# Two of eight w_ada loads summed by TensorE, x loaded first and turned by scaled diagonals, and one more slot in phase two

## The chip, the cores and the metric

The kernel runs on the 8 cores of one Trainium2 chip. Each core computes 64 of the 512 output positions, and for that it works on all positions up to its own, padded at the front to 512. Nothing is exchanged between cores. The metric is the device time of the slowest core, in microseconds (us). Five engines take part: TensorE (PE), VectorE (DVE), ScalarE (ACT), GpSimd (POOL) and SyncE (SP), which issues most DMAs.

## The reference, cut to what matters

Only the first lines of a layer are touched by the change. From the condition vector `c` a projection gives shift, scale and gate of both halves; the input is normalised, scaled and shifted, and projected.

```python
cond = jax.nn.silu(c)                                      # (1, 2048)
mod = jnp.einsum("bd,de->be", cond, w_ada[l]) + b_ada[l]   # w_ada: 2048 x 12288 float32
sh_m, sc_m, ga_m, sh_f, sc_f, ga_f = jnp.split(mod, 6, axis=-1)
h = modulate(rms_norm(x, norm_mix_pre[l]), sh_m, sc_m)     # h * (1 + scale) + shift
y = hybrid_mixer(h, w_in[l], ...)                          # attention heads and delta-rule heads
x = x + ga_m[:, None, :] * rms_norm(y, norm_mix_post[l])
h = modulate(rms_norm(x, norm_ffn_pre[l]), sh_f, sc_f)
y = conv_ffn(h, w_up[l], ...)                              # and the second residual
```

## The kernel before, in words

All weights are float32. For a product in full precision each weight tile is split into a high part (ScalarE, `w_hi`) and a low part (VectorE, `w_lo`), the activations into `x_hi` and `x_lo`, and TensorE makes three products. Every engine's order is written out by hand; semaphores tie them together. Loads of w_ada and w_in share eleven slots of 1 MB (three `raw`, four `raw_early`, four in `kv`), filled in the order of `MIX_LOADS` by SP, in order; `MIX_SLOT` says which slot a load takes, and SP waits until that slot's last user is through. The `kv` tiles hold x first, so a load into them waits until x is turned (`xt_done`).

**Start.** SP loads the constants, b_ada and c, then w_ada. ScalarE issues the four loads of x (1 MB each) from its own queue, squares and sums each block, takes the roots of all four, scales a block and has TensorE transpose it (`turn_x`, four groups of four 128 x 128 transposes), each group copied to `xnT` by ScalarE. GpSimd issues nine small loads of rows (`rows_in2`), the mask, and five broadcast loads of head biases and gains (`hb`, `gain_rows`), then the 24 narrow columns of w_in (`fab_raw`).

**Phase A** has four quarters. For a quarter, the shift and scale of 512 features are needed: w_ada's two blocks of 512 columns, in eight loads of 256 rows. VectorE multiplies each row block by its element of `cond` and adds it to an accumulator (`ada`, L1578 and L1580, two steps per load, 128 x 1024), sixteen steps in all. TensorE then sums the accumulator over the partitions with eight matmuls of one column (`ada_sums`, L639), VectorE adds the bias into `mod` (L1555) and makes `s_mix` (`mods`). With these ScalarE scales and VectorE shifts four feature blocks of `xnT` (L1599), ScalarE and GpSimd split them, and TensorE makes the products of the first six w_in loads (`first_part`, three parts per quarter, L692 to L703). VectorE's list `A_ORDER` weaves the w_ada steps of the next quarter between shifts and low parts.

**Phase two**, from the first convolution step (L1682), takes w_in loads 6 to 17 for two value heads, a group of queries of each kind and more; then come the delta-rule steps, the attention, the output projection and the channel mixer.

## Time and profile before

| | us |
|---|---|
| median of 3 runs | 1348.41 |
| lowest, highest | 1348.31, 1355.63 |
| the profiled execution's own time | 1355.32 |
| its span, on core 3, the slowest | 1353.3 |
| spans of the other cores | 1340.3 to 1351.7 |
| TensorE, VectorE, ScalarE, GpSimd busy | 1126.4, 1041.5, 681.7, 228.4 |

The span runs from the first to the last instruction of a core; the device time lies about 2 us above the span of the slowest core. A busy share is a mean over stages that have different limits, so the stages are to be read one by one.

### The profile page before, as it was taken

The numbers are of one execution on the slowest core, as the hardware profiler recorded it, in microseconds if no ns is written. First come the engines' busy times: TensorE is split into PE (matmuls) and PEld (weight loads), VectorE is DVE, ScalarE is ACT, GpSimd is POOL, SyncE is SP. The second block draws the span as 40 slices with busy tenths as digits, with TensorE's granted clock in tenths as the row PEclk, the third lists the DMA queues.
The fourth block names the chain that finished last, engine by engine and source line by source line (L and its number), as shares of the span: only waits on it lengthen the run. The fifth ranks groups of instructions, "written<-read, shape, count | busy, mean of one in ns | idle before, by whom it ended". The sixth has DMA issues, their size and how long they took to land. (4 is left out here: it accounts for less than half of the span.)

```text
span 1353.3 us, 14621 instructions; the slowest of 8 cores (1340.3 to 1353.3 us)
## 1 busy us (share of the span) xinstructions
PE 1126.4 (83%) x5438; PEld 835.1 (62%) x5438; DVE 1041.5 (77%) x1323; ACT 681.7 (50%) x864; POOL 228.4 (17%) x154
## 2 busy tenths in 40 slices
PE   0476669798989898899888977997998989797976
PEld 0365557677867777787776765655555555554553
DVE  0578868867886866767847767587899999989896
ACT  2622226646445363422223113586776777676766
POOL 2011110021312213134211000000121222222210
PEclk9876779899999999999989888997998999999988
DMA  9898952736565554657567986899999999999991
GB/s 219 265 273 273 297 155 76 201 114 215 166 203 148 187 186 142 203 148 205 175 197 248 285 270 206 255 311 325 321 336 327 331 324 329 335 334 327 324 357 69
DMA packets 149254, 326.82 MB, mean 241 GB/s; under 512 B 6098, under 2 KB 61570, under 8 KB 142974
## 3 DMA queue, kind: packets, MB, share of 16 engines
q1 hardware_dynamic: 146560, 316.06, 72.9%
q0 software_dynamic: 2016, 5.60, 2.6%
q10 hardware_dynamic: 608, 4.23, 0.9%
q8 instruction: 43, 0.70, 0.2%
q14 instruction: 27, 0.22, 0.1%
HBM read 325.31 MB, written 0.56 MB: 241 GB/s over the span
## 5 line engine op out<-in xcount | busy, mean ns | idle before, releaser
L1075 ACT ACTIVATE w_hi<-raw 128x1024 fp32r<-128x1024 f32 x164 | 169.2, 1053 | 151.9 <-DMA raw<-w_in 125.7
L1540 DVE TENSOR_TENSOR w_lo<-raw,w_hi 128x1024 fp32r<-128x1024 f32 x160 | 205.7, 1300 | 40.7 <-ACT w_hi L1075 39.9
L1540 DVE TENSOR_TENSOR w_lo<-raw_ffn,w_hi 128x1024 fp32r<-128x1024 f32 x159 | 213.2, 1365 | 16.7 <-ACT w_hi L1075 15.7
L1075 ACT ACTIVATE w_hi<-raw_ffn 128x1024 fp32r<-128x1024 f32 x176 | 183.9, 1057 | 68.3 <-PE acc L1033 26.7
L591 PE MATMUL acc<-x_hi,w_hi 128*128 128x512 f32 x416 | 173.9, 418 | 10.3 <-DVE w_lo L1540 9.9
L593 PE MATMUL acc<-x_lo,w_hi 128*128 128x512 f32 x416 | 173.1, 416 | 0.0
L595 PE MATMUL acc<-x_hi,w_lo 128*128 128x512 f32 x416 | 170.7, 410 | 0.0
L1580 DVE SCALAR_TENSOR_TENSOR ada_one<-raw,cond,ada_one 128x1024 f32<-128x1024 f32 x97 | 130.1, 1342 | 25.4 <-DMA raw<-w_ada 22.6
L1049 PE MATMUL G<-w_hi,hid 128*128 128x512 f32 x176 | 81.3, 462 | 26.7 <-DVE w_lo L1540 23.0
L1500 POOL TENSOR_TENSOR work<-work,cst 128x512 f32<-128x512 f32 x48 | 74.2, 1553 | 165.3 <-PE G L621 108.4
L591 PEld LDWEIGHTS acc<-x_hi,w_hi 128*128 128x128 f32 x416 | 81.9, 197 | 29.1 <-issue 13.4
L595 PEld LDWEIGHTS acc<-x_hi,w_lo 128*128 128x128 f32 x416 | 81.5, 196 | 15.1
L593 PEld LDWEIGHTS acc<-x_lo,w_hi 128*128 128x128 f32 x416 | 81.9, 197 | 14.2 <-issue 0.5
L1528 POOL TENSOR_TENSOR w_lo<-raw_ffn,w_hi 128x1024 fp32r<-128x1024 f32 x17 | 43.4, 2555 | 241.3 <-ACT w_hi L1075 241.3
L1031 PE MATMUL acc<-w_hi,h_hi 128*66 128x512 f32 x176 | 71.6, 407 | 11.4 <-DVE w_lo L1540 8.7
L1050 PE MATMUL G<-w_lo,hid 128*128 128x512 f32 x176 | 76.1, 433 | 0.0
L1225 ACT ACTIVATE work<-G 128x512 f32<-128x512 f32 x40 | 23.8, 595 | 99.9 <-PE G L572 99.9
L621 PE MATMUL G<-work 128*128 128x128 f32 x432 | 58.0, 277 | 15.9 <-POOL work L1508 12.1
L1032 PE MATMUL acc<-w_lo,h_hi 128*66 128x512 f32 x176 | 70.5, 401 | 0.0
L1843 DVE TENSOR_TENSOR work<-work,G 128x256 f32<-128x256 f32 x40 | 16.8, 419 | 69.8 <-PE G L829 69.7
L1033 PE MATMUL acc<-w_hi,h_lo 128*66 128x512 f32 x176 | 70.3, 399 | 0.0
L1049 PEld LDWEIGHTS G<-w_hi,hid 128*128 128x128 f32 x176 | 36.5, 207 | 54.0 <-DVE w_lo L1540 39.3
(372 smaller groups left out, 2337.5 us busy)
## 6 DMA issues: line engine op xcount, KB each, us to landing
raw<-w_ada SPq DMA_DIRECT2D x62, 1024.0 KB, 6.1
raw_ffn<-w_up SPq DMA_DIRECT2D x52, 1024.0 KB, 22.0
raw<-w_in SPq DMA_DIRECT2D x49, 1024.0 KB, 6.9
raw_ffn<-w_down SPq DMA_DIRECT2D x26, 1024.0 KB, 24.1
raw<-w_up SPq DMA_DIRECT2D x20, 1024.0 KB, 21.8
kv<-w_ada SPq DMA_DIRECT2D x32, 512.0 KB, 11.0
raw<-w_ada SPq DMA_DIRECT2D x24, 512.0 KB, 11.2
raw_ffn<-w_out SPq DMA_DIRECT2D x10, 1024.0 KB, 17.6
```

What stands on the lines that cost most here:

```text
L591: mm(acc[u % 2][:, :], hi[:, c], xs(x_hi, k), start=k == 0, stop=False)
L593: mm(acc[u % 2][:, :], hi[:, c], xs(x_lo, k), start=False, stop=False)
L595: last = mm(acc[u % 2][:, :], lo[:, c], xs(x_hi, k), start=False, stop=k == KB - 1)
L1031: mm(dst, xt(h2_hi, k), hi, start=k == 0, stop=False)
L1032: mm(dst, xt(h2_hi, k), lo, start=False, stop=False)
L1033: last = mm(dst, xt(h2_lo, k), hi, start=False, stop=k == KB - 1)
L1049: mm(G[q][:, :], lhs, part_at(w_hi, part)[:, c], start=p == 0 and kk == 0, stop=False)
L1050: last = mm(G[q][:, :], lhs, part_at(w_lo, part)[:, c], start=False, stop=p == NB - 1 and kk == 4 * n - 1)
L1075: A(part_at(w_hi, part), src_of(part), ACT.Copy).then_inc(S["hi_ready"], 1)
L1500: TT(heads(Upb[l % 2]), heads(Up_t), over_heads(cs(C_MU + P * (l + 1))), ALU.mult).then_inc(S["upb_ready"], 1)
L1540: TT(part_at(w_lo, part), src_of(part), part_at(w_hi, part).bitcast(F32), ALU.subtract)\
L1580: ins = STT(total, src, cond[:, k:k + 1], total, ALU.mult, ALU.add)
```

## The change

**TensorE sums two loads.** Of each quarter's eight w_ada loads, VectorE leaves out number 4 and 5 (`ADA_PE`). TensorE takes their blocks as stationary operand and the column of `cond` as moving operand: for each of eight output columns four matmuls of one column, 32 in all (`ada_columns`), ahead of the sums. VectorE adds both results and the bias, one add more. The slots of these loads are free when TensorE is through (`ada_cols`), and SP and, ahead of the first split, ScalarE wait for it.

**x first.** The four x loads move from ScalarE's queue to SP's, ahead of w_ada. Of the constants only 264 columns are loaded at once; the masks follow behind the first seven w_ada loads (`cst_masks`). Blocks are no longer scaled by ScalarE: VectorE makes a diagonal of the reciprocal roots (`diagonal`), and `turn_x` multiplies the block by it, which turns and scales at once. The diagonals of blocks 1 to 3 stand in VectorE's list between the first w_ada steps.

**GpSimd's queue.** The five broadcast loads move from the start to behind the fourth `x_lo` block of the first quarter.

**A fifth slot.** For the first ten loads behind phase A slot 9 stays in the ring, so five slots take turns instead of four.

```diff
+ADA_PE = (4, 5)
...
-A_ORDER = [("ada", n) for n in range(8)]
+A_ORDER = [("diag", 1), ("ada", 0), ("diag", 2), ("ada", 1), ("diag", 3)] + [("ada", n) for n in range(2, 8)]
...
+A_ORDER = [x for x in A_ORDER if x[0] != "ada" or x[1] % 8 not in ADA_PE]
...
-    _free = (0, 1, 2, 7, 8, 9, 10) if _at < N_PHASE_A else (0, 1, 2, 10) if _at < N_KV_SLOT_END else (0, 1, 2)
+    _free = (0, 1, 2, 7, 8, 9, 10) if _at < N_PHASE_A else (0, 1, 2, 9, 10) if _at < N_PHASE_A + 10 else (0, 1, 2, 10) if _at < N_KV_SLOT_END else (0, 1, 2)
...
-    elif _at < N_PHASE_A + 4:
+    elif _at < N_PHASE_A + 5:
...
-                    if before == "ada":
-                        sp.wait_ge(S["ada_step"], 2 * m + 2)
+                    if before == "ada" and on_pe(m):
+                        sp.wait_ge(S["ada_cols"], m // 8 + 1)
+                    elif before == "ada":
+                        sp.wait_ge(S["ada_step"], ada_steps_to(m))
...
-            sp.dma_start(cst[:, :], consts).then_inc(S["cst_in"], 16)
+            sp.dma_start(cst[:, 0:C_INC], consts[:, 0:C_INC]).then_inc(S["cst_in"], 16)
...
+            for b in range(4):
+                sp.dma_start(x_tok[b], xw[b * P:(b + 1) * P, :]).then_inc(S[f"x_in{b}"], 16)
             for at in range(len(MIX_LOADS)):
                 mix_load(at)
+                if at == N_RAW + N_EARLY - 1:
+                    sp.dma_start(cst[:, C_INC:N_CONST], consts[:, C_INC:N_CONST]).then_inc(S["cst_masks"], 16)
...
+            def ada_columns(g):
+
+                loads = [8 * g + n for n in ADA_PE]
+                for n in loads:
+                    pe.wait_ge(*mix_landed(MIX_AT["ada", n]))
+                blocks = [(n, kk) for n in loads for kk in range(2)]
+                for c in range(8):
+                    for n, kk in blocks:
+                        k, col = n % 8 * 2 + kk, kk * 1024 + c * P
+                        last = mm(nb[:, 64 + c:65 + c], mix_place(MIX_AT["ada", n])[:, col:col + P], cond[:, k:k + 1],
+                                  start=(n, kk) == blocks[0], stop=(n, kk) == blocks[-1])
+                last.then_inc(S["ada_cols"], 1)
...
-                    pe.wait_ge(S["ada_step"], 16 * (ada_n + 1))
+                    if ada_n < N_FIRST:
+                        ada_columns(ada_n)
+                    pe.wait_ge(S["ada_step"], ada_steps_to(8 * ada_n + 7))
...
             def turn_x(b):
-                pe.wait_ge(S["x_scaled"], b + 1)
+                pe.wait_ge(S["x_diag"], b + 1)
                 for k4 in range(4):
...
-                    turn(G[2 + idx % 2], x_tok[b][:, k4 * 512:(k4 + 1) * 512]).then_inc(S["xt_done"], 1)
+                    for h in range(GRP):
+                        last = mm(G[2 + idx % 2][:, h * P:(h + 1) * P], x_tok[b][:, (4 * k4 + h) * P:(4 * k4 + h + 1) * P],
+                                  x_diag[b], start=True, stop=True)
+                    last.then_inc(S["xt_done"], 1)
...
-            for b in range(4):
-                act.dma_start(x_tok[b], xw[b * P:(b + 1) * P, :]).then_inc(S[f"x_in{b}"], 16)
...
+            def x_copies(b):
+
+                for k4 in range(4):
+                    act.wait_ge(S["xt_done"], 4 * b + k4 + 1)
+                    A(xn_at(b, k4), G[2 + k4 % 2][:, :].rearrange("p (k t) -> p k t", k=4), ACT.Copy)\
+                        .then_inc(S["xn_ready"], 1)
...
             for b in range(4):
                 act.wait_ge(S[f"x_in{b}"], 16)
                 ch(A(junk0, x_tok[b], ACT.Square, accum_out=st[:, b:b + 1]))
-            ch(rsqrt(st[:, 4:8], st[:, 0:4], 1.0 / D))
-            for b in range(4):
-                A(x_tok[b], x_tok[b], ACT.Copy, scale=st[:, 4 + b:5 + b]).then_inc(S["x_scaled"], 1)
-                for k4 in range(4):
-                    idx = 4 * b + k4
-                    act.wait_ge(S["xt_done"], idx + 1)
-                    A(xnT[:, :].rearrange("p (k t) -> p k t", k=KB)[:, 4 * k4:4 * k4 + 4, b * P:(b + 1) * P],
-                      G[2 + idx % 2][:, :].rearrange("p (k t) -> p k t", k=4), ACT.Copy).then_inc(S["xn_ready"], 1)
+                A(st[:, 4 + b:5 + b], st[:, b:b + 1], ACT.Sqrt, scale=1.0 / D, bias=eps).then_inc(S["x_root"], 1)
+                if b:
+                    x_copies(b - 1)
...
-            for k, name in enumerate(("fox_forget_bias", "gdn_dt_bias", "gdn_A_log")):
-                pool.dma_start(hb[:, k * NH:(k + 1) * NH], I[name].to_broadcast([P, NH])).then_inc(S["small_in"], 16)
-            for k, name in enumerate(("fox_out_norm", "gdn_out_norm")):
-                pool.dma_start(gain_rows[:, k * HD:(k + 1) * HD], I[name].to_broadcast([P, HD])).then_inc(S["small_in"], 16)
...
+                if k == 3:
+                    for i, name in enumerate(("fox_forget_bias", "gdn_dt_bias", "gdn_A_log")):
+                        pool.dma_start(hb[:, i * NH:(i + 1) * NH], I[name].to_broadcast([P, NH])).then_inc(S["small_in"], 16)
+                    for i, name in enumerate(("fox_out_norm", "gdn_out_norm")):
+                        pool.dma_start(gain_rows[:, i * HD:(i + 1) * HD], I[name].to_broadcast([P, HD]))\
+                            .then_inc(S["small_in"], 16)
...
-                    TT(two(mod[:, 0:96]), nb[:, 0:8].rearrange("p (s c) -> p s c", c=4), two(vec[:, V_BADA:V_BADA + 96]),
-                       ALU.add).then_inc(S["ada_taken"], 1)
+                    bias = two(vec[:, V_BADA:V_BADA + 96])
+                    if taken < N_FIRST:
+                        ch(TT(two(mod[:, 0:96]), nb[:, 64:72].rearrange("p (s c) -> p s c", c=4), bias, ALU.add))
+                        bias = two(mod[:, 0:96])
+                    TT(two(mod[:, 0:96]), nb[:, 0:8].rearrange("p (s c) -> p s c", c=4), bias, ALU.add)\
+                        .then_inc(S["ada_taken"], 1)
...
+            def diagonal(b):
+
+                v.wait_ge(S["x_root"], b + 1)
+                ch(nc.vector.reciprocal(st[:, 4 + b:5 + b], st[:, 4 + b:5 + b]))
+                TS(x_diag[b], ident, st[:, 4 + b:5 + b], None, ALU.mult).then_inc(S["x_diag"], 1)
+
...
-                if kind == "ada":
+                if kind == "diag":
+                    diagonal(n)
+                elif kind == "ada":
                     run(ada(n, n + 1), 2)
```

On TensorE, at the end of the turn of x, the rows before are these (`G<-cst,kv` is a transpose, `nb<-cst,ada_one` a sum, `G<-x_hi,fab_hi` the first product of the quarter):

```order
33 L572 MATMUL G<-cst,kv 128x128 x3
34 L639 MATMUL nb<-cst,ada_one 128x1 [waits ada_step]
35 L639 MATMUL nb<-cst,ada_one 128x1 x7
36 L692 MATMUL G<-x_hi,fab_hi 128x512 [waits fab_split_lo,h_ready,lo_ready]
37 L693 MATMUL G<-x_lo,fab_hi 128x512
38 L694 MATMUL G<-x_hi,fab_lo 128x512
```

and in the changed kernel these, where `G<-fq,kv` is a product with the diagonal and `nb<-cond,raw_early` a column of a w_ada block:

```order
33 L707 MATMUL G<-fq,kv 128x128 x3
34 L661 MATMUL nb<-cond,raw_early 128x1 [waits raw5,raw4,cond_ready]
35 L661 MATMUL nb<-cond,raw_early 128x1 x31
36 L679 MATMUL nb<-cst,ada_one 128x1 [waits ada_step]
37 L679 MATMUL nb<-cst,ada_one 128x1 x7
38 L736 MATMUL G<-x_hi,fab_hi 128x512 [waits fab_split_lo,h_ready,lo_ready]
39 L737 MATMUL G<-x_lo,fab_hi 128x512
40 L738 MATMUL G<-x_hi,fab_lo 128x512
```

The 32 matmuls of one column stand between the turn and the sums, and wait for two loads.

On VectorE, from the last shift of the first quarter to the next `mod`, before:

```order
22 L1599 SCALAR_TENSOR_TENSOR xnT<-work,mod,xnT 128x512
23 L1580 SCALAR_TENSOR_TENSOR gate<-kv,cond,gate 128x1024 x2
24 L1540 TENSOR_TENSOR w_lo<-raw,w_hi 128x1024
25 L1580 SCALAR_TENSOR_TENSOR gate<-kv,cond,gate 128x1024 x6
26 L1580 SCALAR_TENSOR_TENSOR gate<-raw,cond,gate 128x1024 x4
27 L1580 SCALAR_TENSOR_TENSOR gate<-kv,cond,gate 128x1024 x2
28 L1555 TENSOR_TENSOR mod<-nb,vec 128x2x4
29 L1605 TENSOR_SCALAR s_mix<-mod 128x4
```

and changed:

```order
32 L1661 SCALAR_TENSOR_TENSOR xnT<-work,mod,xnT 128x512
33 L1633 SCALAR_TENSOR_TENSOR gate<-kv,cond,gate 128x1024 x2
34 L1589 TENSOR_TENSOR w_lo<-raw,w_hi 128x1024
35 L1633 SCALAR_TENSOR_TENSOR gate<-kv,cond,gate 128x1024 x4
36 L1633 SCALAR_TENSOR_TENSOR gate<-raw,cond,gate 128x1024 x2
37 L1633 SCALAR_TENSOR_TENSOR gate<-kv,cond,gate 128x1024 x2
38 L1606 TENSOR_TENSOR mod<-nb,vec 128x2x4
39 L1608 TENSOR_TENSOR mod<-nb,mod 128x2x4
```

Of the fourteen w_ada steps that stand here ten are left (two more stand ahead of these rows in both), and `mod` is written in two adds.

## Rows read from the trace of the kernel before

**Rows 1.** Windows by stage: busy us of PE, PEld, DVE, ACT, POOL (x instructions); clock, DMA.

```profile
600.00:700.00 100.00, 92.91 (x591) 79.01 (x590) 68.97 (x76) 27.58 (x43) 25.97 (x18) 0.98 0.59 182
900.00:1000.00 100.00, 87.52 (x397) 54.45 (x396) 87.11 (x133) 73.90 (x95) 8.09 (x3) 0.91 0.99 324
```

**Rows 2.** Timeline of VectorE in phase A: start, us, engine, line, operation.

```profile
71.97 0.17 DVE L1555 TENSOR_TENSOR mod<-nb,vec 128x8 f32<-128x8 f32 x1 [3.16 <-PE nb L639]
...
112.83 0.17 DVE L1555 TENSOR_TENSOR mod<-nb,vec 128x8 f32<-128x8 f32 x1 [3.73 <-PE nb L639]
...
148.73 0.17 DVE L1555 TENSOR_TENSOR mod<-nb,vec 128x8 f32<-128x8 f32 x1 [3.73 <-PE nb L639]
...
178.31 2.60 DVE L1580 SCALAR_TENSOR_TENSOR gate<-kv,cond,gate 128x1024 f32<-128x1024 f32 x2
184.64 0.17 DVE L1555 TENSOR_TENSOR mod<-nb,vec 128x8 f32<-128x8 f32 x1 [3.73 <-PE nb L639]
...
205.89 0.75 DVE L1682 TENSOR_SCALAR kv<-acc,vec 128x512 f32<-128x512 f32 x1 [8.20 <-PE G L703]
```

**Rows 3.** Timeline of TensorE in phase A: sums of the three later quarters.

```profile
109.24 3.55 PE L639 MATMUL nb<-cst,gate 128*128 128x1 f32 x16 [10.63 <-DVE gate L1580]
...
145.15 3.54 PE L639 MATMUL nb<-cst,ada_one 128*128 128x1 f32 x16 [5.60 <-DVE ada_one L1580]
...
181.06 3.54 PE L639 MATMUL nb<-cst,gate 128*128 128x1 f32 x16 [6.44 <-DVE gate L1580]
```

**Rows 4.** Windows of phase A, columns as in Rows 1.

```profile
98.00:109.00 11.00, 0.61 (x3) 0.19 (x1) 7.61 (x6) 0.00 (x0) 0.00 (x0) 0.72 0.99 292
109.00:113.00 4.00, 3.55 (x16) 3.49 (x16) 0.26 (x2) 2.00 (x2) 0.00 (x0) 0.50 1.00 334
113.00:123.00 10.00, 5.62 (x13) 4.46 (x14) 9.11 (x10) 4.34 (x7) 3.25 (x3) 0.50 0.59 209
139.00:145.00 6.00, 0.55 (x3) 0.13 (x1) 5.72 (x5) 1.89 (x2) 0.00 (x0) 0.90 0.98 276
```

**Rows 5.** Timeline of TensorE behind phase two, at full clock.

```profile
302.57 1.06 PE L621 MATMUL G<-work 128*128 128x128 f32 x8
...
415.43 1.84 PE L639 MATMUL nb<-cst,ada_one 128*128 128x1 f32 x16
```

**Rows 6.** Timeline of the start, all engines.

```profile
19.34 1.33 PE L670 MATMUL G<-cst,work 128*128 128x128 f32 x5 [2.30 <-DMA work<-norm_ffn_post]
...
31.60 1.91 ACT L1090 ACTIVATE work<-kv 128x2048 f32<-128x2048 f32 x1 [7.49 <-DMA kv<-xw]
...
36.88 0.75 DVE L1578 TENSOR_SCALAR ada_one<-raw,cond 128x1024 f32<-128x1024 f32 x1 [19.51 <-DMA raw<-w_ada]
...
58.69 2.60 DVE L1580 SCALAR_TENSOR_TENSOR ada_one<-raw_early,cond,ada_one 128x1024 f32<-128x1024 f32 x2 [1.70 <-issue]
...
68.40 2.00 ACT L1075 ACTIVATE w_hi<-raw 128x1024 fp32r<-128x1024 f32 x2 [6.72 <-DMA raw<-w_in]
```

**Rows 7.** Transfers of 20 to 31 us: the total and the software queue.

```profile
DMA packets 514, 1.46 MB, mean 133 GB/s; under 512 B 152, under 2 KB 152, under 8 KB 412
...
q0 software_dynamic: 154, 0.17, 57.8%
```

**Rows 8.** DMA issues of the whole run: KB each, us to landing.

```profile
gain_rows<-gdn_out_norm POOLq DMA_DIRECT2D x1, 64.0 KB, 25.7
```

**Rows 9.** Windows of the start and of phase two, columns as in Rows 1.

```profile
31.00:45.00 14.00, 3.77 (x16) 3.00 (x16) 4.61 (x4) 11.24 (x12) 2.45 (x3) 1.00 1.01 302
45.00:60.00 15.00, 9.43 (x47) 7.81 (x48) 9.79 (x9) 9.98 (x14) 0.00 (x0) 0.83 0.94 270
260.00:275.00 15.00, 10.25 (x42) 7.74 (x41) 12.24 (x25) 7.22 (x9) 1.05 (x1) 0.95 0.93 278
```

**Rows 10.** Timeline of ScalarE in phase two.

```profile
263.10 2.01 ACT L1075 ACTIVATE w_hi<-raw 128x1024 fp32r<-128x1024 f32 x2 [2.92 <-DMA raw<-w_in]
267.45 2.00 ACT L1075 ACTIVATE w_hi<-raw 128x1024 fp32r<-128x1024 f32 x2 [2.34 <-DMA raw<-w_in]
```

More of the change, by code:

```diff
@@ L49 @@
 NL = len(LEVELS)
-C_ID, C_ONE, C_INC, C_STR, C_ML1, C_MU = 0, 128, 256, 384, 512, 640
+C_ID, C_ONE, C_PAD, C_EPS, C_VALID = 0, 128, 256, 256 + NCK, 258 + NCK
+C_INC, C_STR, C_ML1, C_MU = 264, 392, 520, 648
 C_NEG = C_MU + P * (NL + 1)
 C_FOLD = C_NEG + P
-C_PAD = C_FOLD + OWN
-C_EPS = C_PAD + NCK
-C_VALID = C_EPS + 2
-N_CONST = C_VALID + 1
+N_CONST = C_FOLD + OWN
 V_BADA, V_C = 0, 96
@@ L138, in part_of, with on_pe, ada_steps_to @@
     return A_PARTS[part] if part < 2 * N_A else (part // 2, part % 2)
+def on_pe(n):
+    return n < N_ADA0 and n % 8 in ADA_PE
+def ada_steps_to(n):
+    return 2 * sum(not on_pe(m) for m in range(n + 1))
 def freed(at):
     kind, n = MIX_LOADS[at]
+    if kind == "ada" and on_pe(n):
+        n += ADA_PE[-1] + 1 - n % 8
     return A_ORDER.index((kind, n) if kind == "ada" else ("lo", A_PARTS.index((n, 1))))
@@ L327, in build, with xn_at @@
         junk0 = wk[:, 1536:1536 + D]
+        x_diag = [fq[:, b * P:(b + 1) * P] for b in range(4)]
+        def xn_at(b, k4):
+            return xnT[:, :].rearrange("p (k t) -> p k t", k=KB)[:, 4 * k4:4 * k4 + 4, b * P:(b + 1) * P]
         def cs(c, n=P):
@@ L332, in build @@
         ident, ones, eps, one = cs(C_ID), cs(C_ONE), cs(C_EPS, 1), cs(C_EPS + 1, 1)
-        names = """cst_in rows_in1 rows_in2 small_in own_in fab_in fab_stored
+        names = """cst_in cst_masks rows_in1 rows_in2 small_in own_in fab_in fab_stored
             raw0 raw1 raw2 raw3 raw4 raw5 raw6 raw7 raw8 raw9 raw10 more0 more1 more2
-            hi_ready lo_ready lo_pool w_used ada_step ada_sum_done ada_taken
-            x_in0 x_in1 x_in2 x_in3 cleared vec_t vec_ready cond_ready x_scaled xt_done xn_ready
+            hi_ready lo_ready lo_pool w_used ada_step ada_cols ada_sum_done ada_taken
+            x_in0 x_in1 x_in2 x_in3 cleared vec_t vec_ready cond_ready x_root x_diag xt_done xn_ready
             mod_ready h_scaled h_shifted h_hi_done h_ready
@@ L674, in _ @@
                 turn_x(b)
+            pe.wait_ge(S["cond_ready"], 1)
             ada_sums(8)
@@ L741, in _ @@
             pe.wait_ge(S["fab_lg"], 1)
+            pe.wait_ge(S["cst_masks"], 16)
             mm(G[0][:, 0:64], cs(C_INC), R_t[:, 0:64], start=True, stop=True)
@@ L1101, in _ @@
             A(fab_hi[:, :], fab_raw[:, :], ACT.Copy).then_inc(S["fab_split_hi"], 1)
-            act.wait_ge(S["xn_ready"], 16)
-            act.wait_ge(S["ada_step"], 2 * (N_RAW + N_EARLY))
+            act.wait_ge(S["ada_step"], ada_steps_to(N_RAW + N_EARLY - 1))
+            act.wait_ge(S["ada_cols"], 1)
             def h_high(n, ks, parts):
@@ L1462, in _ @@
             pool.dma_start(mask_b, tmask.to_broadcast([P, T])).then_inc(S["own_in"], 16)
[L1463 to L1468 removed]
+            pool.wait_ge(S["x_root"], 4)
             nc.gpsimd.memset(fab_raw[:, KB * NFAB:FAB_W], 0.0).then_inc(S["fab_padded"], 1)
@@ L1486, in _ @@
             pool.wait_ge(S["small_in"], 5 * 16)
+            pool.wait_ge(S["cst_masks"], 16)
             chunk_rows(0)
@@ L1591, in _ @@
             copy(vec[:, 0:P], G[0][:, 0:P]).then_inc(S["vec_ready"], 1)
+            v.wait_ge(S["cst_in"], 16)
+            def diagonal(b):
+                v.wait_ge(S["x_root"], b + 1)
+                ch(nc.vector.reciprocal(st[:, 4 + b:5 + b], st[:, 4 + b:5 + b]))
+                TS(x_diag[b], ident, st[:, 4 + b:5 + b], None, ALU.mult).then_inc(S["x_diag"], 1)
+            diagonal(0)
             v.wait_ge(S["vec_ready"], 1)
@@ L1609, in _ @@
             for kind, n in A_ORDER:
-                if kind == "ada":
+                if kind == "diag":
+                    diagonal(n)
+                elif kind == "ada":
                     run(ada(n, n + 1), 2)
-                    if n == 4:
+                    if n == 0:
                         v.wait_ge(S["vec_t"], 2)
@@ L1763, in _ @@
             nc.vector.memset(S_t, 0.0).then_inc(S["state_ready"], 1)
+            v.wait_ge(S["cst_masks"], 16)
             def step(n, rest):
```

2 lines of the change are left out of this document (1 added, 1 removed).

## The prediction, made before the changed kernel was run

> **What bounds the kernel now.** I read the windows by stage first [rows 1], then phase A engine by engine. Late in the program (900 to 1000 us) DMA is the limit, at a share of 0.99 and 324 GB/s, and before that (600 to 700 us) TensorE, 93% busy at nearly full clock: a microsecond won at the start moves both stages forward and is neither lost nor multiplied there. The edit lies in the first 206 us (phase A) and in the 70 us behind them.
>
> In phase A the reader should look at when `mod` is written [rows 2]: 71.97, 112.83, 148.73 and 184.64 us. The gaps are 40.86, 35.90 and 35.91 us, 112.67 in all. In the last, VectorE is busy from the first shift to its last w_ada step; at 180.91 us it is through, TensorE starts the sums at 181.06, and VectorE writes `mod` 3.73 us after its last step. That quarter is VectorE's; the first gap is 5 us longer. TensorE ends its own product matmuls earlier and waits: 10.63, 5.60 and 6.44 us of idle time stand ahead of the three later sums [rows 3], and its granted clock falls to 0.50 in that idle time and is at 1.00 again only some 10 us after `mod` [rows 4]. From `mod` to the end of the products it is 26.6, 26.7 and 25.9 us (98.6, 139.6 and 174.6 us, each the start of the sums less the idle time ahead of them).
>
> **Part 1: VectorE loses four of sixteen steps per quarter.** A pair of steps takes 2.6 us alone [rows 2], so two loads are 5.2 us, and VectorE's quarter is 35.9 − 5.2 = 30.7 us. That alone would make three gaps of 92.1 us out of 112.67. It comes only if nothing else takes more than 30.7.
>
> **Part 2: TensorE gets 32 matmuls of one column.** Eight of this kind are 16 records in the trace, so these are 64. They stand behind the products of the quarter and ahead of the sums. The nearest rows are the sums, the same form: 16 records take 3.54 us at clock 0.50 [rows 3] and 1.84 us at full clock [rows 5], 0.221 and 0.115 us each. So 64 records are 7.4 us at full clock and 14.2 at half. Which clock? After the products end (98.6, 139.6, 174.6 us) full clock goes on for a while: the means of 0.72 over 98 to 109 us and 0.90 over 139 to 145 [rows 4] are 4.8 us at 1.00 in each and the rest at 0.50, so the fall comes 4.2 us behind the last product. What one-column work does to the clock is seen at the sums themselves: TensorE was busy with them 3.55 of 4.0 us (109 to 113 us in the windows; the two other quarters alike), the clock stayed at 0.50 through them and through the 10 us after; what brought it up were the first dozen products of 512 columns [rows 4]. I take it that the columns hold the clock no better than they raise it. Then 4.2 us run at full clock (36 records) and 28 records at half clock take 6.2: **10.4 us**. TensorE's chain from `mod` to `mod` is then 26.4 products + 10.4 columns + 3.54 sums + 0.4 for waits and the one more VectorE add = **40.7 us**, above the 30.7 of VectorE and above the 35.9 of now. Three gaps of 40.7 are 122.1 us against 112.67: **+9.4 us**, nothing in the first and 4.8 in each of the others. The bounds: columns at full clock throughout (sums too) give 26.4 + 7.4 + 1.84 + 0.4 = 36.0, or 33.1 if the clock then also stays up through the next head; columns at half clock throughout give 44.5.
>
> Two waits are added. Loads 4 and 5 now free their slots when the columns are through, and SP stands in order behind them: nothing is issued from about 21 us after `mod` to the columns' end at 37. By then ten loads (10.5 MB) are issued, which at the 292 to 334 GB/s of the windows in which DMA is full [rows 4] are 31 to 36 us of traffic from 4 us before `mod`, so DMA idles a few microseconds, and the next pair for the columns still lands at about 17 to 21 us after `mod`, ahead of 26. I cost it at nothing; it would cost if the products ended before that. ScalarE's wait for the columns ahead of the first split hides under the sums (2.00 us of splits beside 3.54 of sums, as [rows 3, 6] have them).
>
> **Part 3: the start.** Now the four x blocks, the constants, w_ada and GpSimd's rows share the engines: the last x block is squared from 31.60 us, and the first w_ada step waits 19.51 us, until 36.88 [rows 6]. In 20 to 31 us the software queue takes 57.8% of the engines for 0.17 MB while the core gets 133 GB/s [rows 7]; in the next 14 us it gets 302 [rows 9]. What lands late there are the head biases and gains (64 KB of gains take 25.7 us to land [rows 8]), which move behind the fourth x_lo block, into 80 to 90 us, where DMA has the slack of Part 2. They cost 11 us × (1 − 133/302) = 6.1 us of traffic. What must land until the second w_in load is 16.5 MB (ten loads of 1.05, x 4.2, masks 0.75, the rest small); with 2 MB by 10 us and 305 GB/s after, that is 10 + 47.5 = 57.5 us, against 68.40 now for the split of the first w_in load, which waited for its landing [rows 6]. x is down at about 21 us, load 5 at 44 to 48 (it was used at 58.69), loads 6 and 7 at 51 to 55.
>
> The turn of x costs more: a scale of 2.00 us per block goes, but a transpose of 128 columns becomes a full product of two records. Eight such records take 1.06 us at full clock [rows 5]. Sixteen groups are 17 us at full clock, 34 at twice the price. They can't start before GpSimd's nine small loads land (19.34 us [rows 6]), so x is turned at 43 to 50 us, beside the loads. Then the columns of the first quarter: from about 47 us, 10.4 to 14.2 us, to 60; sums 3.54, and `mod` at **63.5 us** (61 to 67) where VectorE alone would be ready at 57. Against 71.97 that is **−8.5 us** (−11 to −5).
>
> The Trainium skill ("TensorE: Matmul & The Clock Gate", section on PE-mode transpose) says that full clock doesn't engage for transposes. The trace differs: in 45 to 60 us, with nothing but transposes on TensorE, it was granted 0.83 on average [rows 9], so full clock did engage. By the page the turn as products would newly run warm and the first columns begin so, 10.4 us instead of 14.2.
>
> **Part 4: phase two.** Slot 9 joins the ring for ten loads, so each load is issued one release earlier. What it can remove are ScalarE's waits for DMA of 2.92 and 2.34 us [rows 10]; but VectorE is busy 12.24 of the 15 us around them and idle 2.8 [rows 9]. I take **−3 us** (0 to −5.3). The masks (736 KB) loaded behind load 6 are traffic only moved, and needed after 200 us. The tail of phase A stays: from the last `mod` to the first convolution step, 205.89 us [rows 2], 21.2 us.
>
> **Sum**, on the profiled execution (1355.32 us, span 1353.3): −8.5 + 9.4 − 3 = −2.1; the three gaps alone could be from −13.4 (33.1 each) to +20.8 (44.5). I take 40.7, since both of its clock terms come from rows of this phase. The profiled execution lies 6.9 us above the median of the shown runs, 1348.41; the same −2.1 on the median gives the forecast, **1346 us**: a start that is won and lost again in the quarters behind it. A change under 1% (13.5 us) can't be told here from none.
>
> **Rivals.**
> (a) *The clock holds through the columns.* For it: TensorE no longer idles 5 to 11 us, and nothing in the trace shows one-column work that begins at full clock and lasts. Against it: the sums at half clock that never raised it. Time: start −8.5 to −12; gaps of 33.1 to 36.0 us, that is −4.7 to −13.4 in three; tail 0 to −2.6; phase two −3: −16 to −31, middle −23, **1325 us**. It decides whether the clock still reads 1.00 when the last columns run. Traffic sets a floor near it: 9.5 loads, 10 MB, at 300 GB/s are 33 us. The Trainium skill ("TensorE: Matmul & The Clock Gate", Part 1, "What's actually happening") says that the default state is throttled and that activity releases the throttle; if one-column work counts as activity, it gives this case, and the clock beside the sums in the trace speaks against that reading.
> (b) *The columns' own loads come late.* Slower: while SP stands behind `ada_cols`, DMA runs dry, and loads 4 and 5 of the next quarter land more than 30 us after `mod`, when TensorE has idled 4.2 us and its clock has fallen. Then all 64 records run at half clock: at least 30.6 + 14.2 + 3.54 + 0.4 = 48.7 us per gap, 33.5 more in three, −8.5 at the start and −3: +22, **1370 us**; with one of the three gaps so, and the others as forecast, +6. It decides from two gaps. Against it: from SP's release 4 us before `mod` these are the fourth and fifth load, due at 21 us even at the 4 us a load that they take at 262 GB/s.
> (c) *VectorE's relief arrives whole*: the columns fit into the idle time, 30.7 per quarter: −20.6 − 14 − 3 = −38, **1311 us**. It needs 7.4 us of columns inside 5.6 us of idle time, and traffic at 325 GB/s. Hardly.
>
> **Chances.** The forecast's mechanism within 9 us of 1346: 0.61; beyond that on its better side 0.06, on its worse side 0.06; (a) 0.18; (b) 0.07; (c) 0.02. The likeliest case's own range is 1337 to 1355; to hold 8 in 10 the range must reach into (a) and a little to the other side: 1321 to 1360. Faster by over 1% (below 1335): (a), (c) and half of the better side, 0.23. Slower by over 1% (above 1362): (b) and part of the worse side, 0.10. Same: 0.67.
>
> **What would show it.** After: first `mod` at 61 to 67 us; gaps between `mod` writes of 39 to 42 us; no idle time ahead of the columns but VectorE idle some 10 us ahead of each `mod`; the 64 column records in 10 to 11 us with the clock falling among them; load waits of ScalarE at 255 to 270 us gone. If the columns take 7.4 us, (a) is right. If the products end much sooner than 26 us after `mod`, my chain is wrong in its first term.

## The result and the profile after

The changed kernel took 1360.53 us (median of 6 runs, 1359.06 to 1369.82), the kernel before 1349.47 beside it (6 runs, 1347.17 to 1355.63): a ratio of 1.0074, interval 1.0050 to 1.0098. The change made the kernel slower by 0.7%, some 10 us; the forecast had it 2 us faster. The profiled execution took 1361.37 us, its slowest core is core 4 with a span of 1359.6 us, against core 3 with 1353.3 before.

VectorE's timeline on that core answers to [rows 2], with the last two w_ada steps of the first quarter ahead:

```profile
58.87 2.60 DVE L1633 SCALAR_TENSOR_TENSOR ada_one<-raw_early,cond,ada_one 128x1024 f32<-128x1024 f32 x2 [12.73 <-DMA raw_early<-w_ada]
63.36 2.61 DVE L1633 SCALAR_TENSOR_TENSOR ada_one<-raw,cond,ada_one 128x1024 f32<-128x1024 f32 x2 [1.88 <-DMA raw<-w_ada]
...
71.59 0.17 DVE L1606 TENSOR_TENSOR mod<-nb,vec 128x8 f32<-128x8 f32 x1 [5.05 <-PE nb L679]
...
111.53 0.17 DVE L1606 TENSOR_TENSOR mod<-nb,vec 128x8 f32<-128x8 f32 x1 [11.47 <-PE nb L679]
...
151.43 0.17 DVE L1606 TENSOR_TENSOR mod<-nb,vec 128x8 f32<-128x8 f32 x1 [9.01 <-PE nb L679]
...
211.84 0.75 DVE L1746 TENSOR_SCALAR kv<-acc,vec 128x512 f32<-128x512 f32 x1 [7.21 <-PE G L747]
```

The gaps are 39.94 and 39.90 us. In brackets stands what VectorE waits for: 11.47 and 9.01 us now, for the sums, where it waited 3.73 before; over all cores and gaps it is 5 to 13 us. The owner of the quarter has changed. The first `mod`, though, stands at 71.59, where the latest core before had 71.97.

TensorE on the same core, answering to [rows 3]:

```profile
36.00 3.90 PE L707 MATMUL G<-fq,kv 128*128 128x128 f32 x32 [1.50 <-DVE fq L1651]
...
54.28 13.79 PE L661 MATMUL nb<-cond,raw_early 128*128 128x1 f32 x64 [14.38 <-DMA raw_early<-w_ada]
67.93 3.55 PE L679 MATMUL nb<-cst,ada_one 128*128 128x1 f32 x16
...
137.84 10.14 PE L661 MATMUL nb<-cond,kv 128*128 128x1 f32 x64
147.84 3.55 PE L679 MATMUL nb<-cst,ada_one 128*128 128x1 f32 x16
```

The windows around the columns (columns of the view as in [rows 1]):

```profile
54.30:68.00 13.70, 13.70 (x65) 13.70 (x65) 5.72 (x5) 0.00 (x0) 0.00 (x0) 0.50 0.66 196
...
137.80:141.50 3.70, 3.70 (x35) 3.66 (x33) 2.13 (x3) 0.00 (x0) 0.00 (x0) 1.00 0.76 255
141.50:147.80 6.30, 6.30 (x32) 6.30 (x32) 0.92 (x1) 2.00 (x2) 0.00 (x0) 0.51 0.40 141
```

Behind products the first half of the 64 records runs at full clock (3.7 us, granted 1.00), the second at half (6.3 us, 0.51). In the first quarter all 64 run at half, 13.79 us, though TensorE is 100% busy with them: it had turned x by 39.9 us and then waited 14.38 us for w_ada. The first quarter's columns took 13.8 us on all eight cores. DMA is at a share of 0.40 beside the columns' second half, where SyncE waits for `ada_cols`: it issues nothing from about 140 us until the columns end at 148.0.

Where a median and a ratio are given together below, the median is of all runs and the ratio leaves out disturbed ones, which is why they can point apart.

One core is a poor witness for the start, so here are all eight: means over the cores of the profiled executions, in us, each read off that core's timeline, the landings off its trace. "Last load" is the landing of the last of the first quarter's eight w_ada loads; "conv" VectorE's first convolution step, "step" GpSimd's first chunk step; "span" the mean of the eight spans.

```
kernel                             last load  mod 1   gap 1   gap 2   gap 3   mod 4->conv  conv->step   span
before                                  61.8   68.2    38.3    35.9    35.9         20.6        65.7  1345.9
after                                   60.9   67.8    39.9    39.9    39.9         20.7        65.2  1353.8
e1 after, no columns                    61.9   68.3    38.3    35.9    36.1         20.4        65.2  1343.0
e2 before + columns                     60.7   73.6    39.9    39.9    40.0         20.8        66.8  1359.9
e3 after, one load                      61.2   67.6    37.5    33.4    33.5         20.8        65.3  1337.2
e4 after, columns apart                 60.4   66.7    38.9    37.9    38.2         21.0        65.2  1349.6
e5 before, broadcasts at k == 3         57.5   63.9    43.5    35.9    35.9         20.4        65.7  1345.4
e6 e3, broadcasts at the start          64.0   70.4    35.3    33.4    34.9         20.8        65.3  1338.3
e7 e3, broadcasts late                  61.4   67.8    35.8    33.4    34.4         20.9        65.5  1336.8
e8 e1 without the fifth slot            61.2   67.6    38.1    35.9    35.9         20.7        65.4  1343.4
e9 e7, x issued by ScalarE              58.8   65.1    35.6    33.3    34.0         20.8        65.3  1330.5
e10 before, one load in three quarters  56.1   62.3    38.4    33.2    33.6         20.8        65.3  1333.3
e11 before, broadcasts late             56.1   62.3    38.5    35.9    35.9         20.8        65.5  1337.0
```

Spans of one execution each scatter by several us from chip to chip, so times are compared by the ratios below; the stages in this phase repeat to a few tenths where an engine bounds them. From before to after: first `mod` −0.4, the three gaps +9.6 (+1.6, +4.0, +4.0), conv to step −0.5, everything behind −0.9, sum +7.9 in the mean span. Core 3, the core that the prediction read, had both the latest first `mod` (71.97, the others 64.6 to 69.6) and the longest first gap (40.86, the others 36.6 to 38.9). It was the slowest in phase two as well: conv to step took 68.1 us there, 65.0 to 65.7 on the others.

In phase two ScalarE's load waits of [rows 10] are nearly gone, 0.57 us in place of 2.92 and 2.34; it now waits for TensorE:

```profile
268.72 2.15 ACT L1120 ACTIVATE w_hi<-kv 128x1024 fp32r<-128x1024 f32 x2 [0.57 <-DMA kv<-w_in]
272.47 0.60 ACT L1236 ACTIVATE gate<-acc 128x512 f32<-128x512 f32 x1 [1.60 <-PE acc L639]
```

### The profile page after: what moved, and what is told of

It is laid out like the page before. It is cut to its first block and busy times, and to the rows that moved or that the text cites. A ratio compares the mean times of both kernels' runs of the same rounds, so it can differ in the third digit from the quotient of the medians.

```text
span 1359.6 us, 15249 instructions; the slowest of 8 cores (1348.0 to 1359.6 us)
## 1 busy us (share of the span) xinstructions
PE 1168.6 (86%) x5758; PEld 882.4 (65%) x5758; DVE 1024.3 (75%) x1319; ACT 672.5 (49%) x861; POOL 228.6 (17%) x154
## 5 line engine op out<-in xcount | busy, mean ns | idle before, releaser
L1120 ACT ACTIVATE w_hi<-raw 128x1024 fp32r<-128x1024 f32 x158 | 162.7, 1053 | 166.9 <-DMA raw<-w_in 120.4
L1589 DVE TENSOR_TENSOR w_lo<-raw,w_hi 128x1024 fp32r<-128x1024 f32 x154 | 200.6, 1317 | 39.8 <-ACT w_hi L1120 39.5
L1633 DVE SCALAR_TENSOR_TENSOR ada_one<-raw,cond,ada_one 128x1024 f32<-128x1024 f32 x101 | 136.2, 1349 | 25.9 <-DMA raw<-w_ada 23.1
```

The source lines that it names most:

```text
L1120: A(part_at(w_hi, part), src_of(part), ACT.Copy).then_inc(S["hi_ready"], 1)
L1589: TT(part_at(w_lo, part), src_of(part), part_at(w_hi, part).bitcast(F32), ALU.subtract)\
L1633: ins = STT(total, src, cond[:, k:k + 1], total, ALU.mult, ALU.add)
```

## The experiments

All ratios are to the kernel before on the same chip, with 95% intervals. e1 to e4 ran together, e5 to e8, and e9 to e11.

**e1: the changed kernel without columns.**

```diff
-ADA_PE = (4, 5)
+ADA_PE = ()
```

> The changed kernel with all eight loads of each quarter summed by VectorE again and no columns on TensorE; x-first, the diagonals, the moved broadcasts and the fifth slot stay. Theory A, the loss is the columns on TensorE's chain in the three gaps (39.9 us each, against a mean of 38.3, 35.9 and 35.9 over the cores before): the gaps come back to about 36 each, so 11 to 12 us less than the changed kernel, less what VectorE's two loads more cost the start; 1349 to 1352 us, and the first mod within 2 us of a mean of 68 us, since the other parts are worth little. Theory B, the start did get faster and the first quarter's 64 columns (13.8 us at half the clock) ate it: the first mod comes at 60 to 63 us as a mean over the cores and the time is 1340 to 1344 us. Theory C, the start's new order or the moved broadcasts cost by themselves: 1354 or more.

Measured: 1354.01 us against 1354.27, ratio 0.9994 (0.9977 to 1.0010). The later gaps are back at VectorE's 35.9:

```profile
107.52 0.17 DVE L1602 TENSOR_TENSOR mod<-nb,vec 128x8 f32<-128x8 f32 x1 [3.73 <-PE nb L677]
143.43 0.17 DVE L1602 TENSOR_TENSOR mod<-nb,vec 128x8 f32<-128x8 f32 x1 [3.72 <-PE nb L677]
```

Theory A holds, by the ratio and the gaps: the columns are the whole loss, and all the rest of the change together is worth nothing measurable. The theories' absolute times were set against 1349.5 us for the kernel before, which took 1354.27 on this chip, so that the 1354.01 doesn't speak for theory C. Theory B falls: the first `mod` stays at 68.3 without them.

**e2: the kernel before with the columns alone**, `ADA_PE = (4, 5)` with its waits and the second addition.

> The kernel before with the TensorE columns of loads 4 and 5 alone; start, broadcasts and slots as before. Theory A: the gaps are 39.9 us each as in the changed kernel and the time is 1357 to 1361 us, with the first mod where it was, a mean near 68 us, give or take 2. Theory B: without the earlier x the columns of the first quarter start after the turns and end later, so the first mod moves to 72 us or more as a mean and the time is 1363 or more. Theory C, the columns by themselves cost nothing and the rest does: 1350.

Measured: 1369.11 us, ratio 1.0097 (1.0080 to 1.0115). The gaps are again 39.9, theory A, and the first `mod` comes 5.4 us later than before, theory B; theory C falls. On core 4 the columns can't begin until x is turned:

```profile
55.57 3.47 PE L589 MATMUL G<-cst,kv 128*128 128x128 f32 x16 [2.58 <-ACT kv L1126]
58.84 10.55 PE L653 MATMUL nb<-cond,raw_early 128*128 128x1 f32 x64
69.25 3.55 PE L671 MATMUL nb<-cst,ada_one 128*128 128x1 f32 x16
```

So the early turn of x does work: it takes the first quarter's columns off the path (73.6 to 67.8). It pays for the columns and for nothing beyond them.

What the clock does behind the transposes differs by core. On cores 4 and 7 the 64 records took 10.55 us, about half of them at full clock; on the other six cores, behind the same transposes, they took 13.65. The windows around them, core 4 and then core 0:

```profile
58.60:69.30 10.70, 10.70 (x68) 10.70 (x66) 4.15 (x4) 1.32 (x3) 0.00 (x0) 0.66 0.51 113
```

```profile
58.30:72.00 13.70, 13.70 (x66) 13.70 (x66) 5.56 (x5) 1.09 (x2) 0.00 (x0) 0.50 0.67 181
```

The Trainium skill ("TensorE: Matmul & The Clock Gate", section on PE-mode transpose) has it that full clock doesn't engage for transposes. The trace of before disagrees, on core 3:

```profile
57.23 1.10 PE L572 MATMUL G<-cst,kv 128*128 128x128 f32 x8 [2.58 <-ACT kv L1093]
58.58 1.97 PE L572 MATMUL G<-cst,kv 128*128 128x128 f32 x8 [0.25 <-ACT xnT L1097]
```

Eight records of transposes took 1.10 us at full clock and the next eight 1.97 us at half. The mean of 0.83 [rows 9] is too high, though: the trace of that core has no clock record before 48.2 us, the view counts such time as 1.00, and the transposes there follow each other at the pace of half clock.

**e3: the changed kernel with one load on TensorE**, `ADA_PE = (4,)`.

> The changed kernel with one load of each quarter (load 4) on TensorE, not two: 32 records of columns in place of 64. In the changed kernel's later quarters the first 32 records took 3.6 us at the full clock and the other 32 took 6.7 us while it fell and at half. Theory A, the longer of two chains sets the gap: TensorE's is 25.9 us of products, 3.6 of columns, 3.5 of sums and 0.4 of hand-over, 33.4; VectorE's is that of before less one load of 2.6 to 2.9 us, about 33.0; so gaps of 33.4 to 34.5 us, 5.5 to 6.5 less each than in the changed kernel, and a time of 1340 to 1344 us, 5 to 9 below the kernel before. Theory D, the loads and not the two engines set the gap once VectorE is relieved (in the changed kernel it waited 2.6 and 1.5 us for w_ada loads before its last two): gaps of 36 to 37 and 1348 to 1351 us.

Measured: 1348.31 us, ratio 0.9950 (0.9930 to 0.9970): faster than both. The gap is set by the longer of two chains, and with one load they are nearly level: 33.4 and 33.5 us in the later gaps. TensorE on core 4, first gap and second:

```profile
102.95 3.58 PE L679 MATMUL nb<-cst,gate 128*128 128x1 f32 x16 [4.48 <-DVE gate L1633]
132.00 4.24 PE L661 MATMUL nb<-cond,kv 128*128 128x1 f32 x32
136.30 3.57 PE L679 MATMUL nb<-cst,ada_one 128*128 128x1 f32 x16
```

In the second the sums follow the columns at once, TensorE's chain: from `mod` at 106.57, products to 132.00, columns 4.2, sums 3.6. In the first TensorE waits 4.48 us for VectorE, and VectorE waits for loads, theory D in that gap alone:

```profile
92.67 2.61 DVE L1633 SCALAR_TENSOR_TENSOR gate<-kv,cond,gate 128x1024 f32<-128x1024 f32 x2 [2.29 <-DMA kv<-w_ada]
...
100.29 2.61 DVE L1633 SCALAR_TENSOR_TENSOR gate<-kv,cond,gate 128x1024 f32<-128x1024 f32 x2 [1.56 <-DMA kv<-w_ada]
```

**e4: the two loads' columns apart.**

```diff
                 first_part(part)
+                if part in (1, 4, 7):
+                    ada_columns(part // 3 + 1, 0)
                 if part in (2, 5, 8):
```

> The changed kernel with its two loads' columns apart: load 4's behind the middle third of a quarter's products (at the start, as it lands), load 5's ahead of the sums, each freeing its slot when its own columns are done, and one small VectorE addition more. Theory A, half of the columns' price is the clock that falls after some 32 of them: both halves run at the full clock at 3.6 us, so the gaps are 25.9 + 7.2 + 3.5 + 0.4, 37.0 us against 39.9, the first mod is 2 to 3 us earlier than in the changed kernel since load 4's columns lie ahead of load 5's landing, and the time is 1349 to 1352 us. Rival E, the clock falls all the same because of the columns in sum: gaps of 39 to 40 and 1357 to 1361 us.

Measured: 1358.19 us, ratio 1.0027 (1.0009 to 1.0046), between the changed kernel's 1.0074 and e1's 0.9994. The first `mod` came 1.1 us earlier than in the changed kernel, not 2 to 3. Of the 24 gaps 14 were 37.1 to 37.2 us, as theory A has it, and 10 were 39.7 to 40.1, as rival E has it; nine of these had the clock fall among the first half of the columns. TensorE on core 0, second gap, 37.1 us; then on core 4, 40.1 us:

```profile
123.60 3.63 PE L661 MATMUL nb<-cond,kv 128*128 128x1 f32 x32
132.67 3.82 PE L661 MATMUL nb<-cond,kv 128*128 128x1 f32 x32
136.35 3.55 PE L681 MATMUL nb<-cst,ada_one 128*128 128x1 f32 x16
```

```profile
128.62 4.74 PE L661 MATMUL nb<-cond,kv 128*128 128x1 f32 x32
140.90 3.63 PE L661 MATMUL nb<-cond,kv 128*128 128x1 f32 x32
```

On core 0 both halves run at full clock but for the last record or two, and cost 7.5 us where the changed kernel pays 10.1. On core 4 the clock falls at the end of the first half, and the products behind it run at half clock for a while:

```profile
128.50:133.00 4.50, 4.50 (x33) 4.46 (x32) 4.01 (x4) 0.00 (x0) 0.00 (x0) 0.77 1.00 312
133.00:136.00 3.00, 3.00 (x9) 2.42 (x10) 2.09 (x2) 0.00 (x0) 0.00 (x0) 0.50 0.95 276
```

So two loads' columns among products cost 7.5 us; with the fall they cost 8.4, the products behind them lose the rest, and the gap is as long as in the changed kernel. The tenth long gap, core 4's first, is another case: the first half ran at full clock, and the sums then waited 2.48 us for VectorE, which had waited for its last load.

```profile
104.09 3.58 PE L681 MATMUL nb<-cst,gate 128*128 128x1 f32 x16 [2.48 <-DVE gate L1638]
```

That the clock's fall among the columns costs 2.8 us a gap (39.9 against 37.1) is shown for the 14; even so 37.1 us is above the 35.9 of before, and moving two loads in this order can't win.

**e5: the kernel before with the broadcasts at k == 3, alone.** Its edit is the two GpSimd pieces of the change's diff.

> The kernel before with the five broadcast loads (hb, gain_rows) moved behind GpSimd's step k == 3, and nothing else. The prediction priced their place at the start at 6.1 us. Theory F, the start waits for the last of the quarter's w_ada loads, which landed at a mean of 61.8 us over the cores both before and in the variant without columns, so the broadcasts had cover of which the prediction took one core's window for all: the first mod moves from 68.2 by less than 2 us and the first gap by less than 2 us in either direction, the time stays within 0.3% of before. Theory G, they are worth what was forecast and the other start changes take it back: the first mod comes at 62 to 64 us and the time is 4 to 6 us below before. Theory H, in their new place they hold up the second quarter's w_ada loads: the first gap grows by 3 us or more.

Measured: 1355.67 us against 1352.01, ratio 1.0032 (1.0009 to 1.0055). The start does gain, theory G for its size: first `mod` 63.9, −4.3 us, so theory F falls. And the first gap takes it back, theory H: 43.5 us, +5.2, and with it falls the time that theory G had. VectorE on core 1:

```profile
63.82 0.17 DVE L1557 TENSOR_TENSOR mod<-nb,vec 128x8 f32<-128x8 f32 x1 [3.16 <-PE nb L639]
...
90.57 2.60 DVE L1582 SCALAR_TENSOR_TENSOR gate<-kv,cond,gate 128x1024 f32<-128x1024 f32 x2 [4.62 <-DMA kv<-w_ada]
...
104.31 2.60 DVE L1582 SCALAR_TENSOR_TENSOR gate<-kv,cond,gate 128x1024 f32<-128x1024 f32 x2 [4.10 <-DMA kv<-w_ada]
110.65 0.17 DVE L1557 TENSOR_TENSOR mod<-nb,vec 128x8 f32<-128x8 f32 x1 [3.73 <-PE nb L639]
```

VectorE took up loads at 90.57 and 104.31 us, after waiting 4.62 and 4.10 us for them; both had been on the queues together with the broadcasts, which were issued from 78.5 us and down at 90.4. In before the same core's first gap was 37.0 us, with one wait for w_ada in it:

```profile
91.44 5.32 DVE L1580 SCALAR_TENSOR_TENSOR gate<-raw,cond,gate 128x1024 f32<-128x1024 f32 x4 [1.17 <-DMA raw<-w_ada]
```

With x first even the start's gain is gone (e1: 68.3). The windows of core 0 in before, e5 and e1, in that order, 0 to 5 and 20 to 31 us:

```profile
0.00:5.00 5.00, 0.00 (x0) 0.00 (x0) 0.76 (x2) 0.00 (x0) 3.23 (x10) 1.00 0.59 149
...
20.00:31.00 11.00, 1.07 (x5) 0.67 (x4) 0.00 (x0) 5.11 (x6) 0.00 (x0) 1.00 0.96 159
```

```profile
0.00:5.00 5.00, 0.00 (x0) 0.00 (x0) 0.76 (x2) 0.00 (x0) 3.23 (x10) 1.00 0.61 195
...
20.00:31.00 11.00, 0.29 (x2) 0.00 (x0) 3.76 (x4) 8.53 (x9) 0.00 (x0) 1.00 0.99 338
```

```profile
0.00:5.00 5.00, 0.00 (x0) 0.00 (x0) 0.76 (x2) 1.28 (x1) 3.23 (x10) 1.00 0.51 81
...
20.00:31.00 11.00, 8.71 (x70) 8.14 (x69) 3.29 (x6) 8.46 (x15) 0.00 (x0) 1.00 1.01 296
```

On core 0 the broadcasts took half of the traffic in 20 to 31 us (159 against 338 GB/s). The cores differ in this: four of them moved 133 to 159 GB/s in before, the other four 223 to 263, a mean of 200 against 323 in e5. With x first in SyncE's queue, behind its three small loads, 81 GB/s move on core 0 in the first 5 us (66 to 81 over the cores of e1), where ScalarE's issue at once gives 137 to 205 over the cores of before.

**e6: e3 with the broadcasts back at the start.**

> The kernel with one load on TensorE, its broadcasts back at the start where the kernel before had them. In the run with one load the first gap was 37.5 us as a mean (33.9 to 42.2 by core) against 33.4 in the two later ones, and on the core of 42.2 us the last two w_ada loads of the second quarter, issued at about 79 and 84 us, landed at 100.7 and 104.6 while the broadcasts were on the queues (82.7 to 98.1). Theory H: the broadcasts there make the difference, so the first gap falls to 34 to 35 us; if the start pays nothing for them (theory F) the time is 2 to 3 us below the variant with one load, 1336 to 1342 on a chip on which before takes 1349.5; if it pays the forecast's 6 us (G), 3 us above it. Theory I, the first gap is long because DMA stood part idle at 55 to 65 us and the loads began late: it stays at 37 us.

Measured: 1349.27 us, ratio 0.9991 (0.9971 to 1.0011). The first gap falls by 2.2 us to 35.3, theory H, but the start pays 2.8 for it (70.4), between F's nothing and G's 6, and theory I, which kept the gap at 37, falls; the third gap grew to 34.9, which none of the theories names.

**e7: e3 with the broadcasts behind all sixteen GpSimd steps.**

> The same with the broadcasts behind all sixteen of GpSimd's steps, after the fourth mod. Theory H with G: start and first gap are both free of them and this is the fastest, the first mod at 67.6 us or less, gaps of 34 to 35, 33.4 and 33.4, 2 to 4 us below the variant with one load. Theory I: nothing changes in the first gap, and the time is that of the variant with one load. Rival: they land 15 us after they are issued, which is when GpSimd needs them for its first rows, and the stretch from the first conv to the first step grows from 65.3 us by up to 5.

Measured: 1345.49 us, ratio 0.9954 (0.9933 to 0.9975). The fourth `mod` comes at 171.4 us against e3's 172.0, the first gap is 35.8, and conv to step holds at 65.5: the rival is out. Theory H has it in the first gap, 1.7 us shorter, but the 2 to 4 us in the time didn't come: it can't be told from e3.

**e8: e1 without the fifth slot**, the free lists as they were.

> The changed kernel without columns and without the fifth slot in phase two. The prediction gave the slot 3 us. In the traces the stretch from the first conv to the first step, in which the slot works, took 65.7 us as a mean over the cores before and 65.2 both in the changed kernel and in the variant without columns. Theory J, the slot is worth what those means say: 65.7 us again and a time within 1 us of the variant without columns. The prediction's step: 68 us and 3 us more.

Measured: 1352.92 us, ratio 1.0009 (0.9985 to 1.0033). Conv to step takes 65.4 us against e1's 65.2. The slot is worth a few tenths in its stage, as theory J has it; the times alone, 1.0009 against e1's 0.9994, would not exclude the 3 us of the prediction.

**e9: e7 with x issued by ScalarE at once.**

```diff
-                sp.dma_start(x_tok[b], xw[b * P:(b + 1) * P, :]).then_inc(S[f"x_in{b}"], 16)
+                act.dma_start(x_tok[b], xw[b * P:(b + 1) * P, :]).then_inc(S[f"x_in{b}"], 16)
```

> The kernel with one load on TensorE and late broadcasts, its x loads issued by ScalarE at once, as before the change, and not by SyncE behind its wait. With x first the cores had moved 0.38 to 0.41 MB in the first 5 us against 0.85 to 0.87 in the kernels with the old start (68 to 86 GB/s against 137 to 185 in the windows), and the last of the first quarter's w_ada loads landed at a mean of 61.4 to 61.9 us against 57.5 in the kernel before with its broadcasts moved. Theory K, x first in SyncE's one queue is what took back the broadcasts' gain: half or more of the 4 us comes back, a first mod of 64 to 66 us and 1 to 3 us off the end if the first gap doesn't take them. Rival L, it is the number of bytes ahead of the last w_ada load and not who issues them: the first mod stays at 67 to 68 us.

Measured: ratio 0.9938 (0.9900 to 0.9976); the medians of all runs are 1352.55 and 1350.71 us. The first `mod` comes at 65.1 us, 2.7 earlier, with the second at 100.8 in place of 103.6: theory K. Its ratio is the lowest of the study, though the intervals of e3, e7 and e10 overlap it. Core 2:

```profile
0.00:5.00 5.00, 0.00 (x0) 0.00 (x0) 0.76 (x2) 0.00 (x0) 3.22 (x10) 1.00 0.66 188
```

Over the eight cores it is 130 to 197 GB/s.

**e10: the kernel before with one load in the quarters 1 to 3 and late broadcasts.**

> The kernel before with its own start and slots, one load (load 4) on TensorE in the quarters 1 to 3 alone, and the five broadcasts behind GpSimd's sixteen steps: no x-first, no diagonals, no fifth slot. First mod 63.9 us as in the kernel before with broadcasts moved; then, if the engines set the gaps, 33.4 each, a fourth mod at 164 and 7 us less than the variant with one load and late broadcasts; if the loads set the second mod (theory M: it came at 103.6 to 107.4 us in all runs with or without a better start), a first gap of 38 to 40, then 33.4 twice, a fourth mod at 169 to 171, and a time within 2 us of that variant.

Measured: 1344.26 us, ratio 0.9958 (0.9918 to 0.9997). First `mod` at 62.3, first gap 38.4 and a time within 2 us of e7's by the ratios: theory M, though the fourth `mod`, at 167.4, is earlier than its 169 to 171. Without x first, diagonals and fifth slot it stands where e9 stands (168.1).

**e11: the kernel before with late broadcasts alone.**

> The kernel before with the five broadcasts behind GpSimd's sixteen steps and nothing else. The move to k == 3 gave a first mod 4.3 us earlier and a first gap 5.2 us longer. Theory H, the gap grew because the broadcasts lay in it: a first mod at 64 us, a first gap of 36 to 39, and 3 to 5 us off the end. Theory M, the second mod is bound by the loads' bytes from the start on, so that a gain at the start is taken back in the first gap whatever lies there: a first gap of 41 us or more and less than 2 us off the end.

Measured: 1353.03 us against 1350.71, ratio 1.0005 (0.9959 to 1.0050). VectorE on core 0:

```profile
56.76 2.61 DVE L1580 SCALAR_TENSOR_TENSOR ada_one<-raw,cond,ada_one 128x1024 f32<-128x1024 f32 x2 [1.47 <-DMA raw<-w_ada]
...
63.09 0.17 DVE L1555 TENSOR_TENSOR mod<-nb,vec 128x8 f32<-128x8 f32 x1 [3.15 <-PE nb L639]
...
102.17 0.17 DVE L1555 TENSOR_TENSOR mod<-nb,vec 128x8 f32<-128x8 f32 x1 [3.73 <-PE nb L639]
```

First `mod` 62.3, first gap 38.5, second `mod` at 100.9 where before had 106.5 and e5 107.4: theory H in the phase, though not in the time. But both theories have their part. In e9, e10 and e11 the second `mod` stands at 100.8, 100.7 and 100.9 although the first came at 65.1, 62.3 and 62.3: with the broadcasts out of both stretches, the second follows the loads from the start on, and not the first `mod`. The 5.6 us that the phase gains is 0.4% and lies at the edge of the interval; the times neither show it nor exclude it.

## Why the prediction was wrong

**Parts 1 and 2, the gaps, held.** Forecast 40.7 us, measured 39.9 on every core. VectorE is relieved and waits; TensorE's chain is 25.6 to 26.9 us of products, 9.4 to 10.7 of columns (forecast 10.4, with the clock falling among them), 3.6 of sums with the hand-over, for which 0.4 more had been put. e1 and e2 show from both sides that the columns alone do this, and rival (a), columns at full clock, fell: e4 shows what it would have been with the sums at half clock, 37.1. Rivals (b) and (c) didn't occur, though DMA does run short beside the columns, at a share of 0.40, as (b) had it. The sum of the gaps, +9.6 over the cores, is right through two errors that cancel: the bound of the gaps was 0.8 us high, and the first gap before was 38.3 us as a mean, not core 3's 40.86.

**Part 3, the start, is the step that failed**: −8.5 us forecast, −0.4 measured. Three things were wrong in it.
- *The base.* It was set against core 3's 71.97, the latest of eight; the mean was 68.2, so some 4 us of the gain were that core's own late loads, which in the next execution fell to another core. After, core 3 was the earliest at 64.07 and core 4 the latest at 71.59.
- *What waits last.* The start ends at the landing of the quarter's last w_ada load, 6.4 us ahead of the first `mod` in before, e1 and e5 alike (68.2 − 61.8, 68.3 − 61.9, 63.9 − 57.5). I had load 5 down by 44 to 48 us, load 6 and 7 by 55, and the columns as the last term; on core 4 the columns stood idle for load 5 until 54.28 us, and VectorE took up load 7 at 63.36. The columns were last there by 2 us, against e1 not at all in the mean.
- *The traffic.* The broadcasts cost 4.3 us at the start (e5), not 6.1. The 6.1 was worked out from core 3's 133 GB/s, the lowest of eight; the same working on the means over the cores, 11 × (1 − 200/323), gives 4.2. And x first costs 4.4 (e5 to e1), for which I had nothing: some 2.7 of it is the late issue by SyncE (e7 to e9), the rest wasn't taken apart. The two cancel.

**The place of the broadcasts** was costed at nothing, "where DMA has the slack of Part 2". e5 shows +5.2 us in the first gap. In the changed kernel the columns' chain covers that, and so it does no harm there; it takes effect as soon as the columns shrink (e3, 37.5 us in the first gap against 33.4).

**Part 4, the slot**: −3 us forecast, −0.5 measured over conv to step, 0.2 between e8 and e1. The waits that it was to remove did go; ScalarE now waits for TensorE in their place. The error was to count ScalarE's waits where TensorE was busy 10.25 of 15 us and VectorE 12.24 [rows 9], and ScalarE wasn't the engine that ends last. The base was core 3's here too: on that core the stage took 68.1 us, 2.4 above the mean.

By the mean span the forecast was −2.1 and the result +7.9. Of the 10.0 us between, the start holds 8.1, the slot 2.5, the gaps 0.2, the tail of phase A 0.1, and all behind phase two −0.9.

What stays open: why the gains of e6, e10 and e11 up to the fourth `mod` (4.4, 10.9 and 5.6 us) don't show in full in the time (1.2 and 5.7 us by the ratios, and nothing, with intervals of ±3, ±5 and ±6); why e6, e7 and e9 have some third gaps of 35 to 37 us; and what takes the rest of the 4.4 us of x first.

## What to carry to other kernels

Work moved from the engine that ends last to the one that idles before it pays until both chains are level, and not by the amount removed: here one load of eight gave −2.5 us a gap and two gave +4.0, so write out both chains for each amount that could be moved. Read a stage's length on all cores before taking one core's as the base of a sum: here the slowest core was the slowest of eight by chance in each of the stages that looked improvable, and in the next execution it was another. Ask of each transfer that is moved to where nobody waits whether the next deadline counts the same bytes.

## What the runs showed of the hardware

- After 14 us without work 64 records of one column back to back, TensorE busy with them throughout, ran at a granted clock of 0.50 from end to end (13.79 us). Behind products the granted clock was 1.00 for their first 3.7 us and 0.51 for the 6.3 us after. In e4, with 32 at a time between products, the first 32 of a gap ran at full clock in 15 of 24 gaps, and the clock fell among them in 9; the same code on two cores differs in this.
- Behind the same transposes such records took 10.55 us on two cores of e2 and 13.65 on six.
- Five small broadcasts, 0.14 MB in all by the KB of their issues, written by GpSimd's software queue, cost the start 4.3 us (e5). In the rows of before 154 packets of that queue took 57.8% of 16 engines for 11 us [rows 7]: 0.66 us of an engine each (0.578 × 16 × 11 / 154), for 1.1 KB each (0.17 MB / 154).
- SyncE's own issue can take long while earlier loads are still landing. On core 0 of e1 eight pieces took 18.52 us to issue, over a time in which nothing that the profile names held them. What sets it stays open.

```profile
48.80 18.52 SPq L541 DMA_DIRECT2D kv<-w_ada  x8
```
